# Projection tiles in halves, weight casts behind the query casts, and an earlier weight load in a hybrid attention and MoE layer

## What was changed

Four things are changed. The job's projection is issued in halves of a tile (4 of the 8 blocks of the contraction each), and the schedule names halves: in the first stick-breaking pair both halves of tile 0 stand at step 1 and one half at each of steps 2 to 15; in the second pair two halves stand at steps 1 to 4 and one at steps 5 to 12; the first differential pair has its first tile at step 0 instead of ahead of the pair. ScalarE's and VectorE's work on the weights is moved: job 1's stands straight behind the first query and key casts, and the casts for jobs 2 and 3 stand at step 18 of the pair, behind the next pair's query and key casts, instead of at steps 15 to 17. In the norm stage the weights of job 0 are loaded behind the second row tile instead of the third, their cast and subtraction stand at tile 1 instead of tiles 2 to 4, a row tile's projection follows one transpose behind instead of three, and VectorE computes the mean square of the next row behind the scaling of this one. The table load for the exponentials stands ahead of the last read of job 0's projection.

```diff
--- before.py
+++ after.py
@@ -361,17 +361,23 @@
         SB_JOBS, DF_JOBS, LAST_JOB = SB.pairs, SB.pairs + DF.pairs, len(PAIRS)
 
 
-        LATE = [{3: 0, 5: 1, 6: 2, 8: 3, 9: 4, 11: 5, 12: 6, 14: 7},
-                {-1: 0, 1: 1, 3: 2, 5: 3, 7: 4, 9: 5, 11: 6, 12: 7},
-                *[{-1: 0, 0: 1, 1: 3}] * DF_PAIRS,
-                {-1: 0, 0: 1}, {}]
-        EARLY = [{}, {}, *[{1: 2, 2: 4, 3: 5, 4: 6, 5: 7}] * DF_PAIRS,
-                 {2: 2, 3: 3, 5: 4, 6: 5, 8: 6, 9: 7}, {}]
+        LATE = [{1: (0, 1), **{s: (s,) for s in range(2, 2 * T)}},
+                {**{s: (2 * s - 2, 2 * s - 1) for s in range(1, 5)}, **{s: (s + 3,) for s in range(5, 13)}},
+                {0: (0, 1), 1: (4, 5), 2: (8, 9)},
+                *[{-1: (0, 1), 0: (2, 3), 1: (6, 7)}] * (DF_PAIRS - 1),
+                {-1: (0, 1), 0: (2, 3)}, {}]
+        EARLY = [{}, {},
+                 {1: (2, 3), 2: (6, 7), 3: (10, 11), 4: (12, 13), 5: (14, 15)},
+                 *[{1: (4, 5), 2: (8, 9), 3: (10, 11), 4: (12, 13), 5: (14, 15)}] * (DF_PAIRS - 1),
+                 {2: (4, 5), 3: (6, 7), 5: (8, 9), 6: (10, 11), 8: (12, 13), 9: (14, 15)}, {}]
+
+        def done_tiles(halves):
+
+            return [u // 2 for u in halves if u % 2]
 
         def squared_at(j, s):
 
-            tiles = [LATE[j].get(s - 1), EARLY[j].get(s)]
-            return [t for t in tiles if t is not None] if j + 1 >= SB_JOBS else []
+            return done_tiles(LATE[j].get(s - 1, ()) + EARLY[j].get(s, ())) if j + 1 >= SB_JOBS else []
 
         def summed_at(j, s):
 
@@ -439,7 +445,7 @@
                 sp.dma_start(x_all[:, i, :], x_rows[i * P:(i + 1) * P, :]).then_inc(s_x[i], 16)
                 if i == 0:
                     sp.dma_start(attn_gain[:, :], attn_norm.to_broadcast([P, D])).then_inc(s_gain, 16)
-                if i == 2:
+                if i == 1:
                     load_w(0)
             for i in range(4):
 
@@ -577,39 +583,45 @@
                         n += 1
                 return last
 
-            def project(job, t):
-
-                if job:
-                    pe.wait_ge(pj_act, job * T + t)
-                elif t >= 4:
-                    pe.wait_ge(pj_act, t - 3)
-                if t == 0:
-                    pe.wait_ge(w_lo, 3 * job + 3)
+            def project(job, u):
+
+                t, half = u // 2, u % 2
+                if half == 0:
+                    if job:
+                        pe.wait_ge(pj_act, job * T + t)
+                    elif t >= 4:
+                        pe.wait_ge(pj_act, t - 3)
+                    if t == 0:
+                        pe.wait_ge(w_lo, 3 * job + 3)
                 q = slice(t * P, (t + 1) * P)
-                split_product(psum[:, 7 if job else 4 + t % 4, 0:QKV3],
-                              [(aT_hi[:, k, q], aT_lo[:, k, q], w_hi_r[:, k, :], w_lo_r[:, k, :]) for k in range(KD)],
-                              start=True, stop=True).then_inc(pj_ready, 1)
+                last = split_product(psum[:, 7 if job else 4 + t % 4, 0:QKV3],
+                                     [(aT_hi[:, k, q], aT_lo[:, k, q], w_hi_r[:, k, :], w_lo_r[:, k, :])
+                                      for k in range(half * KD // 2, (half + 1) * KD // 2)],
+                                     start=half == 0, stop=half == 1)
+                if half:
+                    last.then_inc(pj_ready, 1)
 
             def late(j, s):
-                if s in LATE[j]:
-                    project(j + 1, LATE[j][s])
+                for u in LATE[j].get(s, ()):
+                    project(j + 1, u)
 
             def early(j, s):
-                if s in EARLY[j]:
-                    project(j + 1, EARLY[j][s])
-
-
-            for t in range(T + 3):
+                for u in EARLY[j].get(s, ()):
+                    project(j + 1, u)
+
+
+            for t in range(T + 1):
                 if t < T:
                     pe.wait_ge(n_a, t + 1)
 
                     pe.wait_ge(n_aT_hi, t + 1)
                     pe.wait_ge(n_aT_lo, t + 1)
                     transpose_tile(a_buf[:, t % 2, :], 2 * (t % 2)).then_inc(n_tp, 1)
-                if t >= 3:
-                    pe.wait_ge(n_aT_hi, t)
-                    pe.wait_ge(n_aT_lo, t)
-                    project(0, t - 3)
+                if t >= 1:
+                    pe.wait_ge(n_aT_hi, 2 + t)
+                    pe.wait_ge(n_aT_lo, 2 + t)
+                    project(0, 2 * t - 2)
+                    project(0, 2 * t - 1)
 
 
             def transpose_qk(a, p):
@@ -913,29 +925,33 @@
                 act.copy(v_of[job % 2][:, t, :], psum[:, bank, 2 * P:QKV3]).then_inc(pj_act, 1)
 
             def late(j, s):
-                if s in LATE[j]:
-                    read_projection(j + 1, LATE[j][s])
+                for t in done_tiles(LATE[j].get(s, ())):
+                    read_projection(j + 1, t)
 
             def early(j, s):
-                if s in EARLY[j]:
-                    read_projection(j + 1, EARLY[j][s])
-
-            for t in range(T + 5):
+                for t in done_tiles(EARLY[j].get(s, ())):
+                    read_projection(j + 1, t)
+
+            for t in range(T + 1):
+                if t >= 1:
+                    act.wait_ge(n_tp, t)
+                    act.copy(aT_hi[:, :, (t - 1) * P:t * P],
+                             banks(2 * ((t - 1) % 2), 2).rearrange("p (a b) -> p a b", a=KD)).then_inc(n_aT_hi, 1)
                 if t < T:
                     act.wait_ge(s_x[t % 4], 16 * (t // 4 + 1))
 
                     act.wait_ge(n_sq, t + 1)
                     act.activation(norm_junk, x_all[:, t, :], ACT.Square, accum_out=ss[:, t:t + 1]).then_inc(n_sq, 1)
-                if 2 <= t < T + 2:
-                    act.wait_ge(n_tp, t - 1)
-                    act.copy(aT_hi[:, :, (t - 2) * P:(t - 1) * P],
-                             banks(2 * (t % 2), 2).rearrange("p (a b) -> p a b", a=KD)).then_inc(n_aT_hi, 1)
-                if t in (2, 3):
-                    high_w(0, t - 2)
-                if t >= 5:
-                    read_projection(0, t - 5)
+                if t == 1:
+                    high_w(0, 0)
+                    high_w(0, 1)
+                if t >= 3:
+                    read_projection(0, t - 3)
+            read_projection(0, T - 2)
             act.wait_ge(s_lam_sum, 2)
             act.activation(lam_exp[:, :], lam_sum[:, :], ACT.Exp).then_inc(s_lam_exp, 1)
+            act.preload_act_table_set("natural_log_exp_and_others")
+            read_projection(0, T - 1)
 
 
             def high_qk(a, p):
@@ -985,8 +1001,9 @@
                     .then_inc(SBS["o_read"], 1)
 
 
-            act.preload_act_table_set("natural_log_exp_and_others")
             high_qk(SB, 0)
+            high_w(1, 0)
+            high_w(1, 1)
 
             def next_qk(a, p):
                 if a.first + p + 1 < LAST_JOB:
@@ -1005,12 +1022,11 @@
                     if 1 <= s <= SB.units:
                         sb_weights(p, s - 1)
                     late(j, s)
-                    if j == 0 and s in (1, 2):
-                        high_w(1, s - 1)
-                    if s in (SB.units - 1, SB.units):
-                        high_w(j + 2, s - SB.units + 1)
                     if s == SB.units + 1:
                         next_qk(SB, p)
+                    if s == SB.units + 2:
+                        high_w(j + 2, 0)
+                        high_w(j + 2, 1)
 
             for p in range(SB.pairs):
                 sb_pair(p)
@@ -1188,21 +1204,25 @@
                                   banks(2 * (t % 2), 2).rearrange("p (a b) -> p a b", a=KD), high.bitcast(F32), ALU.subtract) \
                     .then_inc(n_aT_lo, 1)
 
+            def mean_square_row(t):
+                dve.wait_ge(n_sq, t + 2)
+                dve.tensor_scalar(ms[:, t:t + 1], ss[:, t:t + 1], 1.0 / D, EPS, ALU.mult, ALU.add).then_inc(n_ms, 1)
+
+            mean_square_row(0)
             dve.wait_ge(s_gain, 16)
-            for t in range(T + 2):
+            for t in range(T + 1):
                 if t < T:
-                    for n in ((0, 1) if t == 0 else (t + 1,) if t + 1 < T else ()):
-                        dve.wait_ge(n_sq, n + 2)
-                        dve.tensor_scalar(ms[:, n:n + 1], ss[:, n:n + 1], 1.0 / D, EPS, ALU.mult, ALU.add).then_inc(n_ms, 1)
                     dve.wait_ge(n_rstd, t + 1)
                     if t >= 2:
                         dve.wait_ge(n_tp, t - 1)
                     dve.scalar_tensor_tensor(a_buf[:, t % 2, :], x_all[:, t, :], rstd[:, t:t + 1], attn_gain[:, :],
                                              ALU.mult, ALU.mult).then_inc(n_a, 1)
-                if t >= 2:
-                    low_aT(t - 2)
-                if t in (3, 4):
-                    for n in ((0, 1) if t == 3 else (2,)):
+                if t + 1 < T:
+                    mean_square_row(t + 1)
+                if t >= 1:
+                    low_aT(t - 1)
+                if t == 1:
```

(11 more changed lines are left out.)

## The computation

```python
def hybrid_mixer(a, w_in, w_out, t5_bias, ...):
    proj = a @ w_in                     # (1024, 1024) @ (1024, 3072)
    sb, df, ca = jnp.split(proj, [3 * SB_WIDTH, 3 * SB_WIDTH + 3 * DIFF_WIDTH], axis=-1)
    qa, ka, va = [split_heads(t, SB_HEADS) for t in jnp.split(sb, 3, axis=-1)]
    ya = stick_breaking_attention(qa, ka, va)
    ...
    merged = jnp.concatenate([merge_heads(ya), merge_heads(yd), merge_heads(yc)], axis=-1)
    return merged @ w_out

def stick_breaking_attention(q, k, v):  # per head, per block of 128 queries
    z = jnp.einsum('bhqd,bhkd->bhqk', qb, k) * scale
    log_keep = jnp.where(earlier, jax.nn.log_sigmoid(-z), 0.0)
    between = lax.cumsum(log_keep, axis=3, reverse=True) - log_keep
    w = jnp.where(earlier, jnp.exp(jax.nn.log_sigmoid(z) + between), 0.0)
    return jnp.einsum('bhqk,bhkd->bhqd', w, v32)

h = h + hybrid_mixer(rmsnorm(h, attn_norm), ...)
h = h + hierarchical_moe(rmsnorm(h, ffn_norm), ...)
```

## Where the time went without the edit

| quantity | before |
|---|---|
| time, median of 3 runs | 1525.18 us |
| time of the profiled execution | 1523.24 us |
| span of the profile | 1521.5 us |
| TensorE busy | 1313.4 us (86%) |
| VectorE busy | 995.7 us (65%) |
| ScalarE busy | 826.0 us (54%) |
| GpSimd busy | 456.0 us (30%) |
| mean granted TensorE clock | 0.95 |
| TensorE busy in 0 to 10, 10 to 20, 20 to 30 us | 0.00, 3.65, 4.86 us |
| TensorE busy in 60 to 80, 80 to 100 us | 12.85, 14.58 us |
| granted clock in 60 to 80, 80 to 100 us | 0.84, 0.73 |
| TensorE busy in 140 to 160, 240 to 260 us | 15.81, 14.75 us |

### Its profile

One profiled execution on the slowest core, in us unless ns is written; L12 is line 12 of the kernel. 1 busy time (PEld: TensorE's weight loads), 2 busy tenths in 40 slices (PEclk: granted clock), 3 DMA queues, 4 the chain that ended last, 5 costly groups with the idle time before them and its releaser, 6 DMA issues.

```text
span 1521.5 us, 21048 instructions
## 1 busy us (share of the span) xinstructions
PE 1313.4 (86%) x7148; PEld 1131.1 (74%) x7148; DVE 995.7 (65%) x1293; ACT 826.0 (54%) x1030; POOL 456.0 (30%) x426
## 2 busy tenths in 40 slices
PE   4889898988989898799926999999999999999970
PEld 4878897877878787678825887787777777777860
DVE  3356667365474724533376888888888888788855
ACT  4357576344352424511124777777777777777740
POOL 2410142244353421011001334433344434342420
PEclk9989999999999998999957999999999999999995
DMA  6210101020201102030143999999999999999948
GB/s 175 71 42 1 42 1 42 1 56 1 56 18 42 32 1 112 2 138 28 42 179 128 352 369 352 362 366 353 361 366 370 345 373 366 352 357 348 390 152 336
DMA packets 88020, 284.54 MB, mean 187 GB/s; under 512 B 14741, under 2 KB 39573, under 8 KB 70045
## 3 DMA queue, kind: packets, MB, share of 16 engines
q1 hardware_dynamic: 76588, 262.82, 47.4%
q0 software_dynamic: 10224, 16.80, 3.1%
q10 hardware_dynamic: 1152, 4.19, 0.7%
HBM read 277.46 MB, written 26.77 MB: 200 GB/s over the span
## 4 chain that ended last, share of the span: by engine, by line
PE 52%; DMA 15%; DVE 13%; issue 10%; ACT 8%; POOL 1%; SPq 0%; DVEq 0%; POOLq 0%; ACTq 0%
PE psum L575 40%; DMA arena<-in_expert_w_gate_dram 13%; PE psum L697 5%; ACT unit_hi_w L1108 4%; DVE xT_lo L1617 2%; PE psum L666 2%; PE psum L679 2%; DVE unit_lo_w L1528 2%; PE psum L564 1%; DVE arena L1277 1%; ACT arena L960 1%; PE psum L787 1%; DVE arena L1347 1%; DVE arena L1677 1%; ACT w_hi_r L907 1%
## 5 line engine op out<-in xcount | busy, mean ns | idle before, releaser
L1528 DVE TENSOR_TENSOR unit_lo_w<-arena,unit_hi_w 128x2048 fp32r<-128x2048 f32 x210 | 478.2, 2288 | 110.0 <-ACT unit_hi_w L1108 109.4
L1108 ACT CAST unit_hi_w<-arena 128x2048 fp32r<-128x2048 f32 x210 | 401.5, 1914 | 149.1 <-DMA arena<-in_expert_w_down_dram 76.5
L575 PE MATMUL psum<-unit_hi_w,xT_hi 128*128 128x512 f32 x560 | 223.9, 400 | 33.0 <-DVE xT_lo L1617 30.5
L575 PE MATMUL psum<-unit_hi_w,xT_lo 128*128 128x512 f32 x560 | 220.0, 393 | 0.0
L575 PE MATMUL psum<-unit_lo_w,xT_hi 128*128 128x512 f32 x560 | 219.8, 392 | 0.0
L575 PE MATMUL psum<-w_hi_r,aT_hi 128*128 128x384 f32 x512 | 179.5, 351 | 17.5 <-DVE w_lo_r L399 10.1
L575 PE MATMUL psum<-w_lo_r,aT_hi 128*128 128x384 f32 x512 | 173.3, 338 | 0.0
L575 PE MATMUL psum<-w_hi_r,aT_lo 128*128 128x384 f32 x512 | 173.2, 338 | 0.0
L1824 POOL DMA_INDIRECT arena<-f_rows,tok_col x36 | 75.0, 2085 | 306.9 <-issue 280.1
L697 PE MATMUL psum<-arena 128*128 128x128 f32 x816 | 121.6, 297 | 39.0 <-ACT arena L953 32.5
L1277 DVE CUSTOM_DVE_ANT_0 arena<-psum,arena 128x640 f32<-128x640 f32 (+7 forms) x96 | 66.9, 721 | 132.4 <-PE psum L666 127.4
(11 more groups left out here) (207 smaller groups left out, 2338.7 us busy)
## 6 DMA issues: line engine op xcount, KB each, us to landing
arena<-in_expert_w_gate_dram SPq DMA_DIRECT2D x70, 1024.0 KB, 6.9
arena<-in_expert_w_up_dram SPq DMA_DIRECT2D x70, 1024.0 KB, 6.8
arena<-in_expert_w_down_dram SPq DMA_DIRECT2D x70, 1024.0 KB, 7.4
arena<-in_w_in_dram SPq DMA_DIRECT2D x17, 512.0 KB, 5.2
arena<-y_rows SPq DMA_DIRECT2D x8, 1024.0 KB, 10.2
arena<-in_x_dram SPq DMA_DIRECT2D x8, 512.0 KB, 6.5
w_out_in<-in_w_out_dram SPq DMA_DIRECT2D x1, 4096.0 KB, 12.8
arena<-in_x_dram SPq DMA_DIRECT2D x2, 2048.0 KB, 10.5
```

The costliest lines, as they stand in the source:

```text
L575: last = pe.matmul(out, lhs, rhs, start=start and n == 0, stop=stop and n == 3 * len(pairs) - 1)
L1108: act.copy(unit_hi_w[u][:, :, :], unit_in[u]).then_inc(unit_hi, 1)
L1528: dve.tensor_tensor(unit_lo_w[u][:, :, :], unit_in[u], unit_hi_w[u][:, :, :].bitcast(F32), ALU.subtract) \
```

## Timing with the edit

New time over old: 1.0171, so slower.

The changed kernel takes 1550.65 us (median of 4 runs, 1547.67 to 1556.74) against 1525.38 us for the kernel before (median of 4 runs): a ratio of 1.0171, with a 95% interval of 1.0151 to 1.0192. It is slower by 25.3 us. The forecast was 1510 us, faster by 15 us.

What follows compares the result with a forecast made beforehand. Up to the first differential pair TensorE's queue was taken to bound the kernel wherever elementwise chain and weights keep up. Gains of 3.7 + 8.5 + 2 + 1 = 15.2 us gave 1510 us, range 1502 to 1518 us.

Steps and rivals of the forecast that it cites:

- norm stage: Norm stage: first projection at about 23.5 us, 5.5 us earlier, two more transposes of 0.88 us behind it; 3.7 us gained.
- The weights of job 1: Last read of job 0's projection to job 1's first projection: 9 us instead of 17.65 us, 8.5 us gained.
- The first pair: First stick-breaking pair: 2 us gained by half a tile moved behind the last logits, 1 us by the clock.
- The two pair ends: Ends of the stick-breaking pairs: the 1.79 us cast leaves the chain, weights come later; 0 for both together.
- The rival that I named: Bank waits, half a us in 27 steps, and weights 3.4 us late at two pair ends: 20.3 us lost, about 1530 us.

## Afterwards

### Why the prediction was wrong

**What decided the time: a ring of waits in the norm stage.** I had the first projection of job 0 start at about 23.5 us; it started at 23.07 us (29.01 before). I then let the tiles follow at 4.17 us with a transpose of 0.88 us between, for a gain of 3.7 us in the norm stage. That step failed. A row tile took 10.41 us, because each projection stood in a ring of waits: transpose of row t, ScalarE's copy of it, ScalarE's square of row t+1, VectorE's mean square of row t+1, VectorE's low part of row t-1, projection of row t-1, transpose of row t+1. The last read of job 0's projection began at 90.88 us instead of 67.77 us, so the term was -23.1 us and not +3.7 us. With ScalarE's square put ahead of its copy, and nothing else changed, the kernel took 1525.45 us instead of 1550.65 us; with VectorE's low part put ahead of the mean square instead, 1529.24 us. The new norm stage alone, in the kernel before, took 1547.05 us against 1527.70 us. I had the three engines' orders in the diff, but costed the tiles by TensorE's durations alone and did not follow one tile through the waits of all three.

The Trainium skill, in "PSUM — Partial Sum Buffer", section "Engine vs sequencer instructions", says that the queues of ScalarE and VectorE are "strict FIFO". The trace agrees: VectorE stands 7.93 us in front of a mean square of 0.15 us while the low part behind it, of a row copied at 30.59 us, has long had its input (43.09 us).

**The slower clock is a part of that loss and its consequence.** From 34 to 76 us the granted clock is 0.83, and inside one projection the matmuls go at two rates. The windows of the changed kernel and, below, of the one with the square first, and between them two pairs of matmuls of the changed kernel's timeline (start, busy time). The first line names the columns of a window; PEclk is the granted clock:

```profile
core 0: us, PE busy (x) PEld busy (x) DVE busy (x) ACT busy (x) POOL busy (x), PEclk, DMA share, GB/s
34.00:76.00 42.00, 27.74 (x129) 26.80 (x130) 10.30 (x13) 9.96 (x20) 3.12 (x5) 0.83 0.00 1
...
77.10 0.53 PE L581 MATMUL psum<-w_lo_r,aT_hi 128*128 128x384 f32 x1
77.42 0.53 PE L581 MATMUL psum<-w_hi_r,aT_lo 128*128 128x384 f32 x1
...
79.56 0.34 PE L581 MATMUL psum<-w_lo_r,aT_hi 128*128 128x384 f32 x1
79.74 0.33 PE L581 MATMUL psum<-w_hi_r,aT_lo 128*128 128x384 f32 x1
```

```profile
29.00:64.00 35.00, 34.37 (x216) 33.88 (x215) 13.33 (x23) 15.38 (x32) 17.37 (x43) 1.00 0.01 2
```

Behind each wait the starts are 0.32 us apart (77.10 to 77.42), the 1.2 GHz level, and later 0.18 us (79.56 to 79.74), the 2.4 GHz level. That makes a projection 5.99 instead of 4.17 us, 1.8 of the 5.4 us that a tile lost (10.41 less the 5.05 us that it takes with the square first). The waits are the other 3.6 us. With the ring opened the clock is 1.00 and tiles take 4.17 us. The Trainium skill, in "TensorE: Matmul & The Clock Gate", section "What's actually happening", puts it so: "the default state is throttled, and activity releases the throttle"; the two rates here agree.

**The weights of job 1.** I put 9 us instead of 17.65 us between the last read of job 0's projection and the first projection of job 1, for a gain of 8.5 us. The casts allow that: with the norm stage of before and the rest as changed, that projection came at 76.88 us instead of 85.42 us, 8.54 us earlier. In the changed kernel it came 12.3 us after the last read began (90.88 to 103.22), a gain of 5.3 us and not 8.5, since the weights were asked for at 90.19 us only: their load stands in SyncE's queue behind bias lines which GpSimd begins after the last row of the norm stage. With the ring opened by the square, that projection came 13.3 us after the last read (63.35 to 76.64). I had not looked at when the load is asked for. No run moved the load ahead of the bias lines, so what it would give back is not shown.

**The first pair.** I counted 3 us of gain for a half tile moved behind the last logits and for the clock. The stage from the first projection to the transposes for the next pair went from 77.81 to 74.36 us, a gain of 3.45 us.

**The two pair ends.** I counted 0 for them: a 1.79 us cast leaves the chain, late weights balance it. Measured were 3.75 us lost from the transposes for the second pair to those for the first differential pair, and 6.26 us from there to the request for job 5's weights, 10.0 us in all. The casts' place is 7.8 us of that: with the casts for jobs 2 and 3 put back at steps 15 to 17, and the rest as changed, these two stretches were 2.83 and 4.98 us shorter and the first pair only 1.26 us longer, and the kernel took 1545.48 us instead of 1550.65 us. The other 2.2 us stayed with the halves' schedule; which part of it costs them was not tried. The four terms, -23.1, +5.3, +3.45 and -10.0 us, make the 24.4 us by which job 5's weights were late; the whole kernel took 25.3 us longer.

**The rival that I named** (halves leave TensorE waiting for ScalarE to empty the single bank, half a us in each of 27 steps; weights come 3.4 us late at each of two pair ends) was right in its second part only: the moved casts cost 2.83 and 4.98 us there. TensorE's waits for ScalarE to empty the bank stayed as they were, 5.5 us over the changed kernel and 5.3 us over the one before:

```profile
PE psum L581 <- ACT arena L925: 5.5, 10, 0.6
...
PE psum L575 <- ACT arena L913: 5.3, 10, 0.6
```

With the square first and the casts back in the pair, the kernel took 1520.77 us, against 1527.70 us before, so what is left of the change is a gain of 6.9 us. Its trace is 8.8 us ahead of the kernel before at job 5's weights, where 15.2 us were predicted: 5.0 us in the norm stage (3.7 predicted), 4.5 us for the weights of job 1 (8.5), 1.75 us in the first pair (3), and -2.4 us at the two pair ends (0). So behind the ring and the casts the largest miss is the load of job 1's weights.

### What to carry to other kernels

When a loop is shifted on several in-order engines at once, write down for one tile the full circle of waits through all of them, with the work that stands ahead in each queue; an engine that is a quarter busy can still set the pace. A wait that belongs to a later tile goes behind the work that an earlier tile needs (here the mean square behind the low part), and work whose input is there goes ahead of a wait for another engine (here the square ahead of the copy). Before a cast is moved, look at when its input is asked for and what stands ahead of that request in its queue, and whether the next product already stands ready when it begins.

### What the runs showed that I had not expected

- Opening the ring at either of two links was worth nearly the same: periods of 5.05 and 5.40 us, against 10.41 us, and 1525.45 and 1529.24 us in all.
- In the ring TensorE never ran a projection at the higher level from its start: the one at 75.68 us, behind a gap of 3.52 us, begins at the 1.2 GHz level, and the four before it take 5.97 to 6.00 us each.
- A loss at the start came through almost whole at the end: 24.36 us at 349 us into the kernel, 25.3 us in the medians, with 1200 us of other work between.
